# The state-space half of the output product in five pieces between the last hyena stages

### What does this kernel compute?

```python
y_hx = hyena_mixer(p_x[..., COL_HY:], ...)      # x0 * bidir_fft_conv(x1 * v, h_f, h_b, skip)
def merge_groups(p, y_s, y_h, gw):
    ys = rmsnorm(y_s * silu(p[..., COL_ZS:COL_XBC]), gw[:SSD_W])
    yh = rmsnorm(y_h * silu(p[..., COL_ZH:COL_HY]), gw[SSD_W:])
    return jnp.concatenate([ys, yh], axis=-1)
x = x + gate_x[:, None] * (merge_groups(p_x, y_sx, y_hx, gnorm_w[l]) @ w_out[l])
return rmsnorm(x, final_norm_w)
```

### What was edited?

The state-space half for the first 128 tokens is computed over row blocks 0 to 3 ahead of X0, 4 and 5 ahead of the last transform, 6 and 7 ahead of ZH; for the second 128 tokens it is computed over 0 to 3 ahead of the back transform and 4 to 7 behind it. The two groups swap banks. The load of ys and the first piece of its weights are issued behind V's third quarter of tile 7, the other three pieces behind the fourth, each with a semaphore of its own; the hyena half's weights stay behind X0. VectorE weighs ys ahead of the first products and the other hyena columns behind all hyena steps. The square sums of ys move behind the first hyena product. In the opening, eight loads of the modulation weights become five.

```diff
@@ -243,3 +243,4 @@
         self.row_in = [nc.alloc_semaphore(f"a_row_in{n}") for n in range(4)]
-        self.ada_in = [nc.alloc_semaphore(f"a_ada_in{n}") for n in range(KT)]
+        self.ADA = ((0, 2), (2, 4), (4, 6), (6, 7), (7, 8))
+        self.ada_in = [nc.alloc_semaphore(f"a_ada_in{n}") for n in range(len(self.ADA))]
 
@@ -284,7 +285,7 @@
             sp.dma_start(dst, t[name]).then_inc(S["net_in"], 16)
-        for n in range(KT):
-            if n == KT // 2:
+        for n, (a, b) in enumerate(self.ADA):
+            if a == KT // 2:
                 for row in range(4):
                     self.load_row(sp, row)
-            sp.dma_start(self.ada[:, n], t["ada_w"][n, :, 0:2 * D]).then_inc(self.ada_in[n], 16)
+            sp.dma_start(self.ada[:, a:b], t["ada_w"][a:b, :, 0:2 * D].rearrange("k p n -> p k n")).then_inc(self.ada_in[n], 16)
 
@@ -310,3 +311,3 @@
         def modulation(k):
-            pe.wait_ge(self.ada_in[k], 16)
+            pe.wait_ge(self.ada_in[[n for n, (a, b) in enumerate(self.ADA) if a <= k < b][0]], 16)
             if k == 0:
@@ -1763,2 +1764,4 @@
                 yield
+            if not more:
+                yield TAIL
             if tail:
@@ -1767,3 +1770,3 @@
             if not more:
-                project((ct - 1, ZH, 0))
+                yield TAIL
             if tail and more:
@@ -1773,2 +1776,5 @@
                 transform(ct - 1, 3)
+            if not more:
+                yield TAIL
+                project((ct - 1, ZH, 0))
             if more:
@@ -1836,3 +1842,4 @@
             rows = slice(piece * n, (piece + 1) * n)
-            act.dma_start(keep["w_out"][half][:, rows], t["w_out"][:, half * KT + piece * n:half * KT + (piece + 1) * n]).then_inc(keep["w_out_in"][half], 16)
+            landed = keep["w_out_in"][piece if half == 0 else W_OUT_PIECES]
+            act.dma_start(keep["w_out"][half][:, rows], t["w_out"][:, half * KT + piece * n:half * KT + (piece + 1) * n]).then_inc(landed, 16)
 
@@ -1878,6 +1885,4 @@
             if not more:
-                for half in range(2):
-                    for piece in range(W_OUT_PIECES):
-                        if half or piece > 1:
-                            load_w_out(half, piece)
+                for piece in range(W_OUT_PIECES):
+                    load_w_out(1, piece)
             if more:
@@ -1889,2 +1894,5 @@
                 middle((ct, V, 2))
+                if ct == KT - 1:
+                    act.dma_start(keep["ys_own"], t["ys"].rearrange("c p n -> p c n")).then_inc(keep["ys_in"], 16)
+                    load_w_out(0, 0)
                 if not tail:
@@ -1897,5 +1905,4 @@
 
-                act.dma_start(keep["ys_own"], t["ys"].rearrange("c p n -> p c n")).then_inc(keep["ys_in"], 16)
-                load_w_out(0, 0)
-                load_w_out(0, 1)
+                for piece in range(1, W_OUT_PIECES):
+                    load_w_out(0, piece)
             if tail:
@@ -2019,4 +2028,2 @@
                 yield
-            if not more:
-                yield TAIL
             if tail:
@@ -2129,3 +2134,3 @@
 
-    ys_ps = (keep["pj"], keep["tr"])
+    ys_ps = (keep["tr"], keep["pj"])
     yh_ps = (keep["quad"][:, 0:2], keep["quad"][:, 2:4])
@@ -2144,7 +2149,10 @@
     def tensor(pe, ahead):
-        def ssd_output(c):
-            for half in range(2):
-                for k in range(KT):
-                    ins = pe.matmul(ys_ps[c][:, half], yg_s[:, k, c * P:(c + 1) * P], w_out[0][:, k, half * BANK:(half + 1) * BANK], start=(k == 0), stop=(k == KT - 1))
-            ins.then_inc(S["ys_mm"], 1)
+        def ssd_output(c, rows):
+            for k in rows:
+                if c == 0 and k % 2 == 0:
+                    pe.wait_ge(keep["w_out_in"][k // 2], 16)
+                for half in range(2):
+                    ins = pe.matmul(ys_ps[c][:, half], yg_s[:, k, c * P:(c + 1) * P], w_out[0][:, k, half * BANK:(half + 1) * BANK], start=(k == 0), stop=(k == LAST))
+            if k == LAST:
+                ins.then_inc(S["ys_mm"], 1)
 
@@ -2164,24 +2172,27 @@
 
-        for step in ahead:
-            if step == TAIL:
-                break
+        def until_tail():
+            for step in ahead:
+                if step == TAIL:
+                    break
 
+        until_tail()
+        pe.wait_ge(H["tr_used"], QUARTERS * KT)
+        pe.wait_ge(S["yg_s_done"], 1)
+        ssd_output(0, range(0, 4))
+        until_tail()
+        ssd_output(0, range(4, 6))
+        until_tail()
+        ssd_output(0, range(6, KT))
+        until_tail()
         for b in range(2):
             pe.wait_ge(keep["pj_free"][b], (keep["jobs"] + 1 - b) // 2)
-        pe.wait_ge(S["yg_s_done"], 1)
-        pe.wait_ge(keep["w_out_in"][0], 16 * W_OUT_PIECES)
-        ssd_output(0)
-        for step in ahead:
-            pass
-
-        pe.wait_ge(H["prod"], 4 * (ROUNDS - 1))
-        square_sums(0)
-
-        pe.wait_ge(H["tr_used"], QUARTERS * KT)
-        ssd_output(1)
+        ssd_output(1, range(0, 4))
+        until_tail()
+        ssd_output(1, range(4, KT))
 
         pe.wait_ge(S["yg_h_done"], 1)
-        pe.wait_ge(keep["w_out_in"][1], 16 * W_OUT_PIECES)
+        pe.wait_ge(keep["w_out_in"][W_OUT_PIECES], 16 * W_OUT_PIECES)
         pe.wait_ge(H["prod"], 4 * ROUNDS)
         hyena_output(0, 0)
+        square_sums(0)
         hyena_output(0, 1)
@@ -2238,4 +2249,3 @@
         for step in ahead:
-            if step == TAIL:
-                break
+            pass
 
@@ -2371,3 +2378,3 @@
         keep["pj_free"] = [top.enter_context(nc.semaphore(f"pj_free{n}")) for n in range(2)]
-        keep["w_out_in"] = [top.enter_context(nc.semaphore(f"w_out_in{half}")) for half in range(2)]
+        keep["w_out_in"] = [top.enter_context(nc.semaphore(f"w_out_in{n}")) for n in range(W_OUT_PIECES + 1)]
         with nc.cleanup_on_exit():
```

### Where does the old version spend its time?

How to read it: one execution, slowest core, us unless ns; L and a number is a source line. 1 busy time by engine, 2 the same in 40 slices (tenths; PEclk the granted TensorE clock), 3 DMA queues, 4 the chain that set the end, 5 groups by cost and what they waited for, 6 DMA issues and landing times.

```text
span 1195.0 us, 14756 instructions; the slowest of 8 cores (1182.2 to 1195.0 us)
## 1 busy us (share of the span) xinstructions
PE 1088.1 (91%) x5378; PEld 840.8 (70%) x5378; DVE 720.9 (60%) x1249; ACT 429.6 (36%) x789; POOL 342.3 (29%) x281
## 2 busy tenths in 40 slices
PE   4479979999999999898998999999999899999787
PEld 1145768888878888687777787777877777776433
DVE  4568776667644777566473674645746457566533
ACT  3457424344455433322324324243242332423100
POOL 0211100110031101003344453444534345443400
PEclk9689989999999999999899999999999899999978
DMA  8992100101123132005224332332433323317900
GB/s 287 324 298 97 41 31 18 40 24 39 47 76 110 53 90 61 23 1 155 91 82 116 101 109 89 98 115 93 121 89 100 98 90 121 109 53 218 296 23 36
DMA packets 59722, 121.42 MB, mean 102 GB/s; under 512 B 7802, under 2 KB 27708, under 8 KB 58498
## 3 DMA queue, kind: packets, MB, share of 16 engines
q1 hardware_dynamic: 49586, 94.08, 24.8%
q0 software_dynamic: 5120, 16.78, 4.8%
q10 hardware_dynamic: 4944, 9.61, 2.6%
HBM read 100.06 MB, written 20.39 MB: 101 GB/s over the span
## 4 chain that ended last, share of the span: by engine, by line
PE 56%; DVE 15%; issue 11%; POOL 5%; DMA 4%; SPq 4%; ACT 4%; ACTq 0%; DVEq 0%; POOLq 0%
PE pj L144 35%; PE quad L1712 4%; PE quad L521 4%; PE pj L788 3%; POOL buffer L2058 3%; PE quad L822 2%; DMA buffer<-scratch_yh 2%; DVE buffer L1953 2%; DMA buffer<-in_x_rows 2%; PE tr L2148 1%; PE tr L813 1%; PE tr L506 1%; PE quad L2162 1%; SPq L289 1%; SPq L691 1%
## 5 line engine op out<-in xcount | busy, mean ns | idle before, releaser
L144 PE MATMUL pj<-buffer,buffer 128*128 128x512 f32 (+2 forms) x3216 | 711.1, 378 | 35.1 <-DVE buffer L1314 10.2
L144 PEld LDWEIGHTS pj<-buffer,buffer 128*128 128x128 f32 (+1 forms) x3216 | 556.4, 189 | 160.7 <-DVE buffer L1314 18.5
L1926 DVE SCALAR_TENSOR_TENSOR buffer<-pj,buffer,buffer 128x504 f32<-128x504 f32 (+1 forms) x72 | 51.3, 712 | 192.9 <-ACT buffer L1820 192.7
L1820 ACT ACTIVATE buffer<-pj,buffer 128x512 f32<-128x512 f32 (+1 forms) x72 | 54.2, 753 | 304.3 <-PE pj L144 304.3
L753 POOL TENSOR_TENSOR buffer<-buffer,buffer 128x1024 fp32r<-128x1024 f32 x20 | 48.5, 2428 | 283.6 <-ACT buffer L1012 283.5
L2051 POOL TENSOR_TENSOR buffer<-buffer,buffer 128x1024 fp32r<-128x1024 f32 x31 | 73.8, 2379 | 126.1 <-ACT buffer L1805 125.9
L1026 ACT ACTIVATE buffer<-pj,buffer 128x512 f32<-128x512 f32 (+1 forms) x52 | 37.8, 728 | 176.6 <-PE pj L144 148.5
L1181 DVE SCALAR_TENSOR_TENSOR buffer<-pj,buffer,buffer 128x504 f32<-128x504 f32 (+2 forms) x52 | 35.5, 683 | 101.0 <-ACT buffer L1026 100.5
L2058 POOL DMA_INDIRECT buffer<-scratch_f_spec,buffer x64 | 64.2, 1003 | 75.2 <-DVE buffer L1983 34.4
L2061 POOL TENSOR_TENSOR buffer<-buffer 128x512 f32<-128x512 f32 x32 | 43.1, 1348 | 131.1 <-DVE buffer L1946 131.1
L521 PE MATMUL quad<-buffer,buffer 128*128 128x256 f32 (+1 forms) x320 | 71.1, 366 | 8.6 <-POOL buffer L571 8.6
(11 more groups left out here) (195 smaller groups left out, 1266.3 us busy)
## 6 DMA issues: line engine op xcount, KB each, us to landing
buffer<-in_w_in SPq DMA_DIRECT2D x52, 512.0 KB, 3.8
scratch_f_spec<-buffer SPq DMA_DIRECT2D x64, 256.0 KB, 2.4
buffer<-in_ada_w SPq DMA_DIRECT2D x8, 1024.0 KB, 20.0
buffer<-in_x_rows SPq DMA_DIRECT2D x16, 512.0 KB, 12.9
buffer<-in_w_out ACTq DMA_DIRECT2D x8, 1024.0 KB, 17.6
buffer<-in_x_t SPq DMA_DIRECT2D x3, 2048.0 KB, 17.9
buffer<-in_filt_w SPq DMA_DIRECT2D x33, 128.0 KB, 2.5
buffer<-scratch_h_net SPq DMA_DIRECT2D x32, 128.0 KB, 3.2
```

The costliest lines, as they stand in the source:

```text
L144: ins = pe.matmul(out, w[:, a, k], x[b][:, k, at:at + width], start=(k == 0 and n == 0), stop=(k == KT - 1 and n == 2))
L1820: act.activation(conv_of(job), bank(job), ACT.Identity, bias=c[:, 3:4], scale=c[:, 1:2]).then_inc(S["cv_mid"], 1)
```

### How long did it take before?

| | |
|---|---|
| median of the runs | 1196.8 us (lowest 1196.56) |
| profiled execution | 1196.8 us, span of its slowest core (core 0) 1195.0 us |
| spans of the cores | 1182.2 to 1195.0 us, granted clock 0.964 to 0.970 |
| TensorE busy over the span | 1088.1 us (91%) |
| TensorE busy, 1100 to 1116 us | 11.94 of 16.00 us, granted clock 0.89 |
| TensorE busy, 1131 to 1141 us | 3.59 of 10.00 us, granted clock 0.64 |
| DMA share, 1100 to 1116 and 1116 to 1131 us | 0.92 and 1.00 |
| last TensorE matmul ends | 1186.3 us |

### What happened to the run time?

Faster: a run takes 1.2% less time than it did.

| | before | after |
|---|---|---|
| median of all runs, 20 each | 1208.7 us | 1194.53 us |
| lowest run | 1196.37 us | 1179.56 us |
| profiled execution | 1196.8 us | 1182.96 us |
| span of its slowest core | 1195.0 us | 1181.2 us (core 6) |
| spans of the cores, mean | 1189.2 us | 1174.0 us |

The ratio of the runs is 0.9877, 95% interval 0.9842 to 0.9912: the kernel became 1.2% faster, 14.7 us of 1196.8. In many executions of both kernels some of the cores, a pair or a whole die, run at a lower granted clock and longer; the ratio leaves out the worst of these executions, the medians over all runs leave out none and stand some 12 us above the profiled executions.

The account below looks back on a forecast made before the run. No single engine was taken as full: TensorE's 58.0 us before the hyena half held 41.7 us of work, so 16 us come off, about 2 us are given back, predicting 1182 us, range 1177 to 1190.

Parts of the forecast that it names:

- The sum behind it: From X0's projection to the hyena half, 58.0 us hold 41.7 us of needed work; 16 us come off if nothing starves.
- the back transform: Part of the work that must still be done between X0's projection and the hyena half, taken as 3.1 us.
- pieces of the product that fill waits: Seven us of products run during VectorE's and GpSimd's first rounds, the rest between last transforms and around the back transform.
- the pause in its sum: TensorE waits nearly 5 us from the end of the back transform to the second state-space product.
- Block sums freed of the yh reload: On VectorE, block sums no longer wait behind the yh reload; they end near 1130, before TensorE wants them at 1133.
- Waits for weight pieces: About 2 us given back for the second weight piece, which shares a busy DMA with the spectra.
- The way to a slower time: Earlier weight loads delay spectra and w_in, later hyena weights starve the hyena half: 20 us of waits, 1201 us; chance 0.02.
- The opening counted at zero: Grouped modulation loads at the start move the same bytes, so they were counted as zero gain.

### Why the size of the gain was right, and the range and the reason were not

**The size of the gain held.** Forecast was 14.8 us off 1196.8; the ratio of 0.9877 is 14.7 us, and the profiled execution went from 1196.8 to 1182.96 us. The sum behind it was also close: TensorE's work and waits from X0's projection to the hyena half were to shrink from 58.0 to about 44 us, and on the slowest core after, the stretch from the first transforms' end at 1099.64 to the hyena half at 1144.20 is 44.6 us. Part of that is luck. The sum took off all idle time and the slow product, whatever opened the waits, so it does not test the reason given for them; and two of its terms missed in opposite ways, the back transform (3.1 us in the sum, 1.89 measured) and the weight pieces (2 us in the sum, 5.1 on the slowest core).

**The range missed.** The median over 20 runs is 1194.53 us and lies above the stated 1177 to 1190. The step that failed is the level that the gain was taken off: I subtracted it from a median of three runs, 1196.8 us, and drew the range for the gain's error alone. Over 20 runs the kernel before has a median of 1208.7 us, and 14.2 us less than that is what was measured. The three runs themselves reached 1318.89 us and said how far single executions go.

**The main cause, and what I did not separate.** The gain is TensorE's waiting time and the low clock that follows it. In the stretch from tile 7's first transforms to the last matmul (89.2 us before, 73.5 after, means of the cores) its waits fell from 12.4 to 1.8 us, and the other 5.0 us are mostly the same instructions in less time, at a higher granted clock: the second group's product ran 17.02 us on the slowest core from a pause and 14.1 us without. The prediction credited this to pieces of the product that fill waits. The runs put it elsewhere. With the products whole and the loads as before, but the square sums of ys behind the first hyena product and VectorE's block sums ahead of its wait for the yh reload, the stretch is 77.6 us, so 11.5 of 15.7 us come from the order of two waits alone, and pieces and earlier loads together add 4.1 us. The largest single step is the smallest edit: the square sums moved alone give 82.7 us, in one profile; of the runs with that edit the two lowest, 1191.96 and 1192.45 us, stand beside a median of 1197.29 us before. They made TensorE stand 4.25 us, in front of a product that did not need them, for VectorE's sums of squares. The prediction had the pause in its sum, at nearly 5 us, without saying what it waited for. No run has the pieces and the earlier loads with both orders as before, so how much of the pause pieces would fill without the orders is not shown.

**Block sums freed of the yh reload: right in effect, only half the reason.** VectorE's order alone makes 86.9 us and no measurable gain in time, as its 2 us of column gain moved in front of the sums of squares and stretched that wait from 4.25 to 6.12 us. And with that order put back in the whole change the stretch on cores 4 to 7 is 74.2 us against 73.6, as the reload itself had become short: 9.7 us against 21.6 on the slowest cores. The hyena weights were issued within 3 us of it before and come 3 to 9 us behind it now, as X0, which they follow, stands behind a piece of the product. Where all weights that follow X0, two pieces for ys among them, came 6 to 12 us behind the reload, it took 5 to 8 us. The change opens this wait twice.

**Waits for weight pieces: right for the second piece's wait, too small for the slowest core.** The prediction gave back 2 us for the second piece. It was 2.03 and 2.81 us on two of the eight cores, 0.36 to 1.23 on three and none on the rest; the mean of all weight waits is 1.1 us. On the slowest core it was more, 1.28 and 2.03 us of waits and 1.8 us for eight instructions that took 5.40 instead of 3.6 us in the stretch with a granted clock of 0.88: 5.1 us for the term of 2. The term lacked the first piece's wait and the clock.

**The way to a slower time did not come, but it was real.** The forecast named as the way to a slower time that the earlier weight loads hold up the spectra, which VectorE's first products read, and that the later hyena weights starve the hyena half. The spectra did land later, and the first products started 8.6 instead of 6.0 us into the stretch; TensorE had products of ys to do in that time. The hyena weights, issued later, were there when needed. What the pieces cannot bear is late weights of their own: issued as in the kernel before, they make TensorE wait 10.1 us for them, the stretch is 85.6 us, 8 us worse than without any piece, and the ratio 0.9985 (0.993 to 1.0039).

**The opening counted at zero: not contradicted.** With eight loads of the modulation weights put back in the whole change the ratio is 0.9893 (0.9855 to 0.9931) against 0.9877, which the intervals do not tell apart.

**Clock.** In the kernel before, in the 4.7 us between the back transform and the second product, the granted clock was 0.50, the lower level of 1.2 GHz, after TensorE had stood idle, and 0.81 in the 17 us after. The Trainium skill, "TensorE: Matmul & The Clock Gate", section "What's actually happening", names two states, 1.2 GHz idle and 2.4 GHz busy; these rows agree, 0.50 in the pause and 1.00 from 1158 to 1186 us, where TensorE was busy throughout.

### What carries over to other kernels?

Ask of each wait of an engine whether the instructions behind it need what it waits for: moving four small matmuls behind a large product took 6.5 us out of the stretch, more than the 4.1 us of cutting a product into five pieces and loading its weights earlier. Cut work into pieces only with their inputs issued early enough; with late inputs the pieces were 8 us worse than none. And forecast a ratio from the profile, but set the range of a time by the spread of the runs.

### What did the runs show of the hardware?

An 896 KB reload on the SyncE queue took 19 to 23 us on the eight cores when six pieces of weights of 1 MB each were issued on the ScalarE queue within 3 us of it, 7 to 10 us when four pieces came 3 to 9 us behind it and the others had been issued over 10 us before it, and 5 to 8 us when six pieces came 6 to 12 us behind it. On the slowest cores the total DMA share was 0.92 to 1.00 in the first two cases. The Trainium skill, "DMA: Bandwidth & Descriptors", section "Queues, rings and completion order", says that each DMA engine goes round the queues that have work, a packet at a time. That the reload slows when another queue fills beside it fits; the runs do not show the packets' order.

The same product of 128x512 instructions took 13.90 us when TensorE came to it from other work without a wait, and 15.4 to 17.0 us when it came from a pause of some 5 us with only the square sums in it. Waits of up to 2.1 us right ahead of it left it at 13.97 us, waits of 2.9 to 3.3 us made it 15.67 us. An earlier pause can still count: with the square sums moved alone, TensorE waited 1.9 to 4.4 us ahead of the back transform and came to the product from that, and it took 14.6 to 15.0 us on three cores and 13.90 us on the others.
